# Weight pieces of 2 MB over two neighbouring rooms, and a down projection in two column halves

**Trace summary.** One profiled execution on the slowest core, in us unless ns is written; L12 is line 12 of the kernel. 1 busy time (PEld: TensorE's weight loads), 2 busy tenths in 40 slices (PEclk: granted clock), 3 DMA queues, 4 the chain that ended last, 5 costly groups with the idle time before them and its releaser, 6 DMA issues.

```text
span 240.5 us, 3883 instructions; the slowest of 8 cores (237.7 to 240.5 us)
## 1 busy us (share of the span) xinstructions
PE 223.9 (93%) x1320; PEld 132.8 (55%) x1321; DVE 101.5 (42%) x273; ACT 69.1 (29%) x136; POOL 10.7 (4%) x36
## 2 busy tenths in 40 slices
PE   7699999999999999998999999999999999987654
PEld 7589888533958888344438887555333334422110
DVE  3378887577799972176542221141131211101001
ACT  4469310737754233295111223100110100000000
POOL 6730000000000000000000000000000000000000
PEclk9999999999999999999999999999999999999999
DMA  5999999999999999999999999999999999999941
GB/s 131 285 319 339 342 337 345 344 330 343 339 323 304 334 341 335 347 335 346 345 326 345 349 335 339 334 316 345 328 344 328 341 331 342 332 341 338 342 170 45
DMA packets 12403, 76.58 MB, mean 318 GB/s; under 512 B 1376, under 2 KB 1760, under 8 KB 4960
## 3 DMA queue, kind: packets, MB, share of 16 engines
q1 hardware_dynamic: 12384, 76.34, 94.6%
HBM read 76.07 MB, written 0.26 MB: 317 GB/s over the span
## 4 chain that ended last, share of the span: by engine, by line
PE 47%; DMA 31%; SPq 14%; ACT 3%; issue 2%; DVE 1%; DVEq 0%; ACTq 0%
DMA ring<-in_weights 27%; PE PS L942 23%; PE PS L988 15%; SPq L394 14%; DMA x_all<-in_x_T 5%; PE PS L999 4%; ACT pm L560 1%; ACT pw L564 1%; PE PS L1225 1%; PE PS L1194 1%; PE PS L1235 1%; ACT whi L476 1%; DVE pw L835 0%; PE PS L1159 0%; PE PS L1170 0%
## 5 line engine op out<-in xcount | busy, mean ns | idle before, releaser
L989 PE MATMUL PS<-ring,hO 128*64 128x512 f32 (+1 forms) x176 | 73.1, 567 | 0.0
L988 PE MATMUL PS<-ring,hO 128*64 128x512 f32 (+1 forms) x176 | 73.1, 567 | 0.0
L988 PEld LDWEIGHTS PS<-ring,hO 128*64 128x64 f32 x176 | 23.1, 137 | 40.7 <-issue 40.5
L942 PE MATMUL PS<-whi,hT_h 128*128 128x512 f32 (+2 forms) x144 | 39.0, 365 | 3.0 <-ACT whi L476 2.9
L942 PE MATMUL PS<-ring_lo,hT_h 128*128 128x512 f32 (+2 forms) x144 | 37.6, 356 | 0.0
L942 PE MATMUL PS<-whi,hT_l 128*128 128x512 f32 (+2 forms) x144 | 37.5, 355 | 0.0
L476 ACT ACTIVATE whi<-ring 128x512 fp32r<-128x512 f32 (+2 forms) x40 | 20.4, 541 | 32.1 <-PE PS L942 23.7
L942 PEld LDWEIGHTS PS<-whi,hT_h 128*128 128x128 f32 x144 | 24.6, 189 | 8.2 <-issue 5.1
L654 DVE TENSOR_TENSOR ring_lo<-ring,whi 128x512 fp32r<-128x512 f32 (+2 forms) x40 | 22.6, 594 | 12.8 <-ACT whi L476 12.1
L942 PEld LDWEIGHTS PS<-ring_lo,hT_h 128*128 128x128 f32 x144 | 25.3, 188 | 4.2 <-issue 0.3
L942 PEld LDWEIGHTS PS<-whi,hT_l 128*128 128x128 f32 x144 | 25.4, 188 | 3.8
(11 more groups left out here) (266 smaller groups left out, 235.7 us busy)
## 6 DMA issues: line engine op xcount, KB each, us to landing
ring<-in_weights SPq DMA_DIRECT2D x58, 1024.0 KB, 23.8
ring<-in_weights SPq DMA_DIRECT2D x12, 768.0 KB, 28.1
ring<-in_weights SPq DMA_DIRECT2D x4, 512.0 KB, 13.4
ring<-in_weights SPq DMA_DIRECT2D x4, 272.0 KB, 8.0
x_all<-in_x_T SPq DMA_DIRECT2D x2, 512.0 KB, 7.4
x_all<-in_x_T SPq DMA_DIRECT2D x1, 768.0 KB, 11.3
x_all<-in_x_head SPq DMA_DIRECT2D x1, 264.0 KB, 3.0
x_ab<-in_x_own SPq DMA_DIRECT2D x1, 256.0 KB, 15.2
```

What stands on the lines that cost most here:

```text
L942: return mm(PS[:, KV_BANK[name][j], c0:c0 + w], (hT_l if part == 1 else hT_h)[:, k, rows], weights_, start=k == 0 and part == 0 and not (s ...
L988: mm(PS[0:OWN, BANK[name], 0:a], lhs, slot_of(name, k, 0, a), start=k == 0, stop=k == kt - 1)
L989: mm(PS[OWN:P, BANK[name], 0:a], lhs, slot_of(name, k, a, w), start=k == 0, stop=k == kt - 1).then_inc(pe_steps, 1)
```

**Starting point.**

| | before |
|---|---|
| median of 3 runs | 240.49 us |
| profiled execution: its time / its span | 242.03 / 240.5 us |
| spans of the 8 cores | 237.7 to 240.5 us |
| PE busy / DVE / ACT | 223.9 / 101.5 / 69.1 us |
| share of the 16 DMA engines taken by the weight queue | 94.6% |
| bytes moved, mean rate over the span | 76.58 MB, 318 GB/s |
| issues of 1 MB, median time from issue to landing | 58, 23.8 us |
| granted TensorE clock, slowest core | 1.000 |

**Reference program.**

```python
h = rms_norm(x, attn_norm)
proj = h @ w_in                      # queries, keys, values, gates of three mixers
y_a = sliding_window_attention(...)  # 8 query heads, 2 KV heads, window 128
y_b = moba_attention(...)            # 8 heads, blocks of 256
y_c = gla_attention(...)             # 4 heads, chunks of 64
merged = g[0] * (y_a @ w_branch_swa) + g[1] * (y_b @ w_branch_moba) + g[2] * (y_c @ w_branch_gla)
x = x + merged @ w_out
h = rms_norm(x, ffn_norm)
x = x + (silu(h @ w_gate) * (h @ w_up)) @ w_down
```

**Patch.** Queries, gate 0 and the FFN's gate and up panels are loaded four row blocks at a time: 2 MB with rows of 16 KB (12 KB for the last FFN group), over two rooms that lie next to each other in memory. The placement picks, of the rooms or pairs of rooms that are free, the one that came free earliest, and, where a pair is needed and there is none, goes on to the next piece that TensorE will have used. The down projection becomes two panels, one for each half of the columns (256 columns of either side), cut into pieces of 8, 8, 6 and of 8, 4, 4, 2, 2, 1, 1 row blocks; the first half's add and write come when its panel is done.

```diff
-PANELS = [("kga", K, KGA_W, 4, 2), ("kb", K, 512, 4, 2), ("q", K, 1024, 0, 2), ("gate0", K, 1024, 0, 2),
+PANELS = [("kga", K, KGA_W, 4, 2), ("kb", K, 512, 4, 2), ("q", K, 1024, 0, 4), ("gate0", K, 1024, 0, 4),
           ("kva", K, 2 * P, 2, 8), ("rqg", K, 768, 0, 2), ("vg", K, 512, 4, 4), ("gate1", K, 1024, 0, 2),
           ("gate2", K, 1024, 0, 2), ("br0", 4, 1024, 0, 2), ("vb", K, 512, 4, 4),
           ("br2", 4, 1024, 0, 2), ("br1", 4, 1024, 0, 2),
           ("out", K, 1024, 0, 2)]
 FW = [512, 512, FH - 1024]
 for _i, _w in enumerate(FW):
-    PANELS += [(f"fg{_i}", K, 2 * _w, 0, 2), (f"fu{_i}", K, 2 * _w, 0, 2)]
-PANELS += [("down", FK, 1024, 0, 2)]
+    PANELS += [(f"fg{_i}", K, 2 * _w, 0, 4), (f"fu{_i}", K, 2 * _w, 0, 4)]
+PANELS += [("down0", FK, 512, 0, (8, 8, 6)), ("down1", FK, 512, 0, (8, 4, 4, 2, 2, 1, 1))]
...
+NEXT_ROOM = {**{s: s + 1 for s in range(SLOTS - 1)}, SLOTS - 1: MORE_SLOT["first_rows"],
+             MORE_SLOT["first_rows"]: MORE_SLOT["last_rows"], MORE_SLOT["last_rows"]: MORE_SLOT["first_rests"],
+             MORE_SLOT["first_rests"]: MORE_SLOT["last_rests"], MORE_SLOT["rope"]: MORE_SLOT["decays"],
+             MORE_SLOT["decays"]: MORE_SLOT["probabilities"], MORE_SLOT["probabilities"]: MORE_SLOT["linear_values"]}
...
-for _i in range(len(CHUNKS)):
-    if not _free:
-        _free.append((PLACE[_freed][0], _freed))
-        _free += [(MORE_SLOT[name], _freed) for name, past in MORE_SLOTS if AT[past][0] == _freed]
+for _i, (_, _cols) in enumerate(CHUNKS):
+    while True:
+        if _cols * 4 <= CHUNK:
+            _found = [(dep, (s,)) for s, dep in _free.items()]
+        else:
+            _found = [(max(dep, _free[NEXT_ROOM[s]]), (s, NEXT_ROOM[s])) for s, dep in _free.items()
+                      if NEXT_ROOM.get(s) in _free]
+        if _found:
+            break
+        for _s in ROOMS[_freed]:
+            _free[_s] = _freed
+        for name, past in MORE_SLOTS:
+            if AT[past][0] == _freed:
+                _free[MORE_SLOT[name]] = _freed
         _freed += 1
-    _s, _dep = _free.pop(0)
-    _uses[_s] += 1
-    PLACE.append((_s, _uses[_s], _dep))
+    _dep, _rooms = min(_found)
+    for _s in _rooms:
+        del _free[_s]
+    _uses[_rooms[0]] += 1
+    ROOMS.append(_rooms)
+    PLACE.append((_rooms[0], _uses[_rooms[0]], _dep))
...
-            dve.wait_ge(pe_steps, DONE["down", 0])
-            for c in COLS:
-                V.tensor_tensor(x_ab[:, c], x_ab[:, c], PS[:, BANK["down"], c], ALU.add).then_inc(y_final, 1)
+            for n, c in enumerate(COLS):
+                dve.wait_ge(pe_steps, DONE[f"down{n}", 0])
+                V.tensor_tensor(x_ab[:, c], x_ab[:, c], PS[:, BANK[f"down{n}"], 0:256], ALU.add).then_inc(y_final, 1)
...
-            pair_panel("down", OrderedRows(aT, DOWN_ORDER), kt=FK, ready=hidden_ready)
+            pair_panel("down0", OrderedRows(aT, DOWN_ORDER), kt=FK, ready=hidden_ready)
+            pair_panel("down1", OrderedRows(aT, DOWN_ORDER), kt=FK)
```

More of the change, by code:

```diff
@@ L82, with pieces @@
     ALL_SLOTS += 1
+def pieces(kt, per):
+    sizes = per if isinstance(per, tuple) else [min(per, kt - k) for k in range(0, kt, per)]
+    first = [sum(sizes[:n]) for n in range(len(sizes))]
+    return list(zip(first, sizes))
 CHUNKS = []
@@ L91 @@
 for _name, _kt, _w, _blocks, _per in PANELS:
+    _starts = dict(pieces(_kt, _per))
     for _k in range(_kt):
-        if _k % _per == 0:
-            _cols = min(_per, _kt - _k) * _w
+        if _k in _starts:
+            _first, _cols = _k, _starts[_k] * _w
             CHUNKS.append((_off, _cols))
@@ L97 @@
             _off += P * _cols
-        AT[_name, _k] = (len(CHUNKS) - 1, (_k % _per) * _w)
+        AT[_name, _k] = (len(CHUNKS) - 1, (_k - _first) * _w)
         if _k == _kt - 1 and _blocks:
@@ L110 @@
 HI_RING = 4
+NEXT_ROOM = {**{s: s + 1 for s in range(SLOTS - 1)}, SLOTS - 1: MORE_SLOT["first_rows"],
+             MORE_SLOT["first_rows"]: MORE_SLOT["last_rows"], MORE_SLOT["last_rows"]: MORE_SLOT["first_rests"],
+             MORE_SLOT["first_rests"]: MORE_SLOT["last_rests"], MORE_SLOT["rope"]: MORE_SLOT["decays"],
+             MORE_SLOT["decays"]: MORE_SLOT["probabilities"], MORE_SLOT["probabilities"]: MORE_SLOT["linear_values"]}
 PLACE = []
+ROOMS = []
 AT_ONCE = -1
-_free = [(s, AT_ONCE) for s in range(SLOTS)]
+_free = {s: AT_ONCE for s in range(SLOTS)}
 _uses = [0] * ALL_SLOTS
 _freed = 0
-for _i in range(len(CHUNKS)):
-    if not _free:
-        _free.append((PLACE[_freed][0], _freed))
-        _free += [(MORE_SLOT[name], _freed) for name, past in MORE_SLOTS if AT[past][0] == _freed]
-        _freed += 1
-    _s, _dep = _free.pop(0)
-    _uses[_s] += 1
-    PLACE.append((_s, _uses[_s], _dep))
+for _i, (_, _cols) in enumerate(CHUNKS):
[12 more added lines that the diff above has]
+                _free[MORE_SLOT[name]] = _freed
+        _freed += 1
+    _dep, _rooms = min(_found)
[4 more added lines that the diff above has]
+    PLACE.append((_rooms[0], _uses[_rooms[0]], _dep))
 HEAD = 16
@@ L169, in build_layer @@
         slot_at = [R_RING + s * CHUNK for s in range(SLOTS)] + [more_at[name] for name, _ in MORE_SLOTS]
-        ring = [at(f"ring{s}", [P, CHUNK // 4], F32, slot_at[s]) for s in range(ALL_SLOTS)]
+        ring = [at(f"ring{s}", [P, CHUNK // 4 * max([len(r) for r in ROOMS if r[0] == s], default=1)], F32, slot_at[s])
+                for s in range(ALL_SLOTS)]
+        assert all(slot_at[b] == slot_at[a] + CHUNK for a, b in NEXT_ROOM.items())
         ring_lo = [at(f"ring_lo{s}", [P, CHUNK // 4], F32R, slot_at[s]) for s in range(ALL_SLOTS)]
@@ L341, in build_layer @@
         BANK = {"q": 0, "gate0": 1, "gate1": 0, "rqg": 4, "gate2": 0, "br0": 4, "br2": 3, "br1": 7, "out": 3,
-                "fg0": 4, "fu0": 5, "fg1": 6, "fu1": 7, "fg2": 0, "fu2": 1, "down": 4}
+                "fg0": 4, "fu0": 5, "fg1": 6, "fu1": 7, "fg2": 0, "fu2": 1, "down0": 4, "down1": 5}
         KV_BANK = {"kga": (0, 1, 2, 3), "kb": (4, 5, 6, 7), "kva": (0, 0), "vg": (6, 7, 1, 5), "vb": (6, 7, 1, 5)}
@@ L1335, in stream @@
         "out": w_out.reshape(K, P, D)[HALVES_ORDER].reshape(D, D),
-        "down": w_down.reshape(FK, P, D)[DOWN_ORDER].reshape(F, D),
-    }
+            }
     for b in range(3):
@@ L1347, in stream @@
         c += w
+    rows = w_down.reshape(FK, P, D)[DOWN_ORDER].reshape(F, D)
+    for n, c in enumerate(COLS):
+        panel[f"down{n}"] = np.concatenate([rows[:, c], rows[:, 512 + c.start:512 + c.stop]], 1)
     parts = []
     for name, kt, w, _, per in PANELS:
-        for k in range(0, kt, per):
-            n = min(per, kt - k)
+        for k, n in pieces(kt, per):
             parts.append(panel[name][k * P:(k + n) * P].reshape(n, P, w).transpose(1, 0, 2).reshape(-1))
```

**Predicted.** The load stream was taken to set the end, through its rate, gaps and tail, with slack on PE: 240.5 + 3 (gap) - 1.7 (tail) - 0.5 (16 KB rows) = 241.3 us, range 238.6 to 244.3.

**Outcome.** The edit cost 2.4% of the run time.

The kernel after takes 246.1 us (median of 6 runs) against 240.52 us before (6 runs). One execution of 268.94 us, in which one die had a lower clock, is not in the ratio, which is 1.0235, 95% interval 1.0196 to 1.0274: slower beyond the noise, while whether by a full 2% stays unclear. Without that execution the median is 245.68 us. The two profiled executions are on the slow side of their kernels: 242.03 us before, above all six runs, and 247.55 us after.

What follows compares the result with a forecast made beforehand.

Steps and rivals of the forecast that it cites:

- That there would be a gap, where, and how long: At the first FFN up panel, waiting for "vb": an average DMA engine dry from about 146.5 to about 152 us, 5.5 us.
- That the lagging engine, which sets the end, stands still for only 3 us: In the gap before "vb" ends: the laggard, 2.5 us behind at 146 if lag grows evenly, loses only 3 us: +3.
- 16 KB rows, -0.5 us: Load rate over the 28 MB behind any gap: 16 KB rows gain 0 to 1%, some 0.5 us.
- Tail behind the last weights, -1.7 us: After the last landing: one half-width block and one add instead of two full-width row blocks and two adds, -1.7 us.
- The way to the other side, larger packets that cut a cost per packet: Over 28 MB, above all on the lagging engine: 2% is 1.7 us, laggard catches up in the gap, 238.6 us.
- "Faster": Whole kernel: the outcome that the change makes it faster, chance 0.24, beside 0.34 within 0.5% and 0.42 slower.

**Why the prediction was wrong: the gap was seen, its way to the end was not.**

Forecast were 241.3 us; measured were 246.1 against 240.52 before. The main cause of the 5.6 us: a piece of 2 MB needs two neighbouring rooms, and when it comes to the FFN's first up panel there are free rooms but no free pair. The issue waits for the end of the value panel "vb", and the load stream, which sets the end of this kernel, stands still. The idle DMA time around 150 us rose from 0.5 to 5.8 us (median of 8 cores), with 0 GB/s for a whole stretch of 3 us. With two panels alone put back into 1 MB pieces the hole was gone and cores at full clock (a mean granted clock above 0.96) spanned 0.9 and, in a second set, 1.65 us less than the kernel before beside them. With nothing but six issues of the kernel before held back they spanned 4.15 and 4.45 us more, and the slowest of them in an execution 4.6 and 5.2 us more.

- **That there would be a gap, where, and how long: right.** I forecast 5.5 us for a mean engine, between 146.5 and 152 us; the eight cores had 3.9 to 7.6, median 5.8. Of this 3.5 to 5.6 us is that stop; on four cores 1.2 to 2.2 us more came at 138 to 143 us, where I had forecast no loss.
- **That the lagging engine, which sets the end, stands still for only 3 us: the step that failed.** I took the lag of the slowest DMA engine to be 4 us at the end and to grow evenly over the kernel, so that 2.5 us of the gap would be caught up, and only 3 would reach the end. The last weight packet lay 3.0 us behind the mean finish before and 1.8 us after, so about 1.2 us was caught up. The last weight packet came 4.7 us later (233.7 to 238.4, medians). In the means of the eight cores the parts are 5.4 us more idle time, 1.3 less lag, and 0.5 more time of the weight packets: 4.6 us.
- **16 KB rows, -0.5 us: not there.** A packet of 16 KB took 780 ns on the slowest core where two of 8 KB take 770; over the 1,024 such packets behind the gap that is 1,024 x 10 ns / 16 engines = +0.6 us, and rows of 12 KB, at 570 ns where two of 6 KB take 582 (means of the cores), give 0.5 us back. The weight packets took 227.2 us per engine before and after (medians). The Trainium skill, "DMA: Bandwidth & Descriptors", section "Measured (HBM→SBUF, 128 partitions, SWDGE, issued from GpSimd)", says that with both cores of an HBM domain streaming each gets roughly half of the domain's bandwidth, about 358 GB/s. The trace agrees: full slices of 6 us move 304 to 357 GB/s with rows of 4 to 16 KB, and a core whose neighbour stood still moved 412 GB/s (median), against 325 while the neighbour streamed.
- **Tail behind the last weights, -1.7 us: nearly right on seven cores** (from 5.5 us to between 3.9 and 4.2). On the slowest core it was wrong: TensorE waited 4 us for a 2 MB piece of the down projection, ran at 1.2 GHz until about 236.6 us, and its span ended 6.0 us after its last weight packet. So in the profiled executions the slowest core's 5.5 us are 5.0 us of a later last packet (235.0 to 240.0) and 0.5 us of tail where -1.7 was forecast. The coarse pieces do no such harm without the gap: with the down projection changed alone, cores at full clock spanned 1.1 us less than before. With the gap they may; that was not tested.
- **One core was reasoned about, the slowest counts: a second miss, of a size that stays open.** In the profiled executions the median core went from 239.2 to 242.5 us, 3.3 us, and the slowest lost 2.2 us more. Before, the stream never waited for TensorE's position at this point, and a core late in "vb" lost nothing: the two latest, which ended it at 150.8 and 151.2 us, spanned 237.9 and 239.3 us. With the gap the stream restarts when "vb" ends, so that delay is paid at the end. The three cores with the latest ends (151.6 to 152.0 us) spanned 243.3 to 246.0 us, the other five (149.7 to 151.0) 239.4 to 242.5. With six issues held back and nothing else changed, the cores at full clock of one execution lay 4.2 us apart (median) and not 1.7. In the other four executions of the kernel after, though, the slowest core spanned only 1.2 to 1.6 us more than the median one, as before (1.3), and the profiled execution before was slower than all six timed runs. So the shift of a typical core is probably over 3.3 us. An estimate: span and time lay 1.5 to 1.6 us apart in the kernel before, so 240.52 us puts its slowest core at 238.9 us and its median core 0.7 to 1.4 us below that (the distances seen in its executions, medians of the sets), against 242.5 us after: 4 to 5 us.
- **A core's gap is its neighbour's gain, which I had not thought of.** The three late cores are each the neighbour of an earlier one. While the late core stood still, cores 1 and 3 moved up to 430 GB/s (core 7 restarted only 2 us before its neighbour), and these pairs spanned 246.0 and 239.4, 243.7 and 239.6, 243.3 and 241.2 us. Cores 4 and 5 both ended "vb" early (149.7 and 149.9 us), stopped together and restarted together at 279 and 295 GB/s; neither caught up, and both spanned 242.4 to 242.5 us. The means of the four pairs are nearly equal, 241.7 to 242.7 us.
- **The way to the other side, larger packets that cut a cost per packet: not there.** "Faster" was given 24%.

What stays open: how much of the loss in an ordinary execution is in every core and how much in the slowest alone, and whether the gap and the coarse down pieces together cost more than apart. In the median of the cores at full clock the two halves of the change, run one at a time in the experiments' sets, cost 2.85 us (all but the down projection) and -1.1 us (the down projection), which is less than the whole change cost the median core (3.3 us). In the sets of the experiments no whole execution of the kernel before was free of cores at a granted clock of 0.81, so that no ratio of whole executions could be had for them.

**What to carry to other kernels.**

Where a load stream sets the end, the number to watch is how far ahead it may issue, in bytes, at the longest stretch in which TensorE frees nothing; write the placement out and set the stream's position beside the times at which rooms come free. Pieces that need two neighbouring rooms leave single rooms idle and shorten that lead: here by four rooms, at the one panel where there was no slack. And where the slowest of eight cores counts, a wait that ties the stream to TensorE's position adds the spread of that position to the end; where two cores share what they can load, the late core pays and its neighbour gains, so look at the pair before reading a single core.

**What the runs showed of the hardware that I had not expected.**

- Two neighbouring cores share their load rate. A core at full DMA share moved 412 GB/s (median of half microseconds) while its neighbour's stream stood still and 325 GB/s while it ran; core 1 moved 426 GB/s at 152 to 154 us beside a core 0 at 0.
- Rows of 6, 8, 12 and 16 KB took 48.3, 48.0, 47.6 and 48.8 ns per KB on one DMA engine while all cores streamed, and rows of 4 KB 47.2 behind the first 20 us: row size was worth nothing here from 4 KB on.
- TensorE's clock fell to half (1.2 GHz) during or just after waits of 2 to 4 us for a piece, and stayed there while it was already busy: on the slowest core from 229.8 to 236.6 us, 5.8 us of it under full load.
- On the chip of the experiments a pair of cores often ran at a granted clock of 0.81 from about 119.5 us on, for some 133 us, in the kernel before as in every other; such cores mostly took 253 to 254 us in all of them, with and without the gap.
